# Norm seams taken one token half at a time, neighbourhood scores in four quarter matmuls, filter network on both row halves

## What was changed

Three things are changed. The norm seams: the squares are kept per token half in a given order; the last fills of a stage before a norm go through half 0 first; the sum and the root of half 0 are issued in the producing stage, before its last fill or its last four; and the first weight split of `ffn_1` and `ffn_2` moves into the stage ahead. The neighbourhood scores: four 64x64 matmuls on the quarters of the array for each row of queries, in place of two 128x128 matmuls whose operand is half zeros; heads are placed in another order in the weights, and the operand with zeros and its four transfers go away. The filter network: its second layer fills both row halves, the third layer takes one column half from each row half, and GpSimd adds the squared filters, which are then summed by one set of matmuls. Some semaphores are shared in place of their own.

```diff
-    def __init__(self, pg):
+    def __init__(self, pg, order):
         m = Mem(pg.big, M_H, M_PARTS)
         self.sums, self.buf = m(2, HALF), m(2, HALF)
-        self.x = pg.x
+        self.x, self.order = pg.x, order
+        self.first = [order.index(v) for v in ((0, 0), (0, 1))]
+        self.last = [order.index(v) for v in ((KT - 1, 0), (KT - 1, 1))]
         self.squared, self.added = pg.shared_sem("norm_squares", 2 * KT), pg.shared_sem("norm_added", 2 * KT - 2)
+    def adds_below(self, i):
+        return i - sum(f < i for f in self.first)
     def square(self, e, i):
-        tile, s = divmod(i, 2)
-        if i >= 4:
-            self.added.wait(e, i - 3)
-        dst = self.sums[:, s, :] if i < 2 else self.buf[:, s, :]
+        (tile, s), a = self.order[i], self.adds_below(i)
+        if i in self.first:
+            dst = self.sums[:, s, :]
+        else:
+            dst = self.buf[:, a % 2, :]
+            if a >= 2:
+                self.added.wait(e, a - 1)
         e.activation(dst, self.x[:, tile, s * HALF:(s + 1) * HALF], ACT.Square).then_inc(self.squared.sem, 1)
     def add(self, e, i):
-        s = i % 2
+        (_, s), a = self.order[i], self.adds_below(i)
+        if i in self.first:
+            return
         self.squared.wait(e, i + 1)
-        if i >= 4:
-            self.added.wait(e, i - 3)
-        e.tensor_tensor(self.sums[:, s, :], self.sums[:, s, :], self.buf[:, s, :], ALU.add).then_inc(self.added.sem, 1)
+        if a:
+            self.added.wait(e, a)
+        e.tensor_tensor(self.sums[:, s, :], self.sums[:, s, :], self.buf[:, a % 2, :], ALU.add).then_inc(self.added.sem, 1)
+    def summed(self, e, s):
+        self.squared.wait(e, self.last[s] + 1)
+        self.added.wait(e, self.adds_below(self.last[s]) + 1)
+class Roots:
+    def __init__(self, pg, squares, rs):
+        self.pg, self.squares, self.rs = pg, squares, rs
+        self.ms, self.rt = pg.shared_sem("norm_sums", 2), pg.shared_sem("norm_roots", 2)
+        squares.roots = self
+    def sum(self, e, s, bank):
+        self.squares.summed(e, s)
+        e.matmul(bank, self.pg.ones, self.squares.sums[:, s, :], start=True, stop=True).then_inc(self.ms.sem, 1)
+    def root(self, e, s, bank):
+        v = self.rs[:, s, :]
+        self.ms.wait(e, s + 1)
+        self.pg.achain(e)(e.activation(v, bank, ACT.Ln, bias=self.pg.eps[:, 0:1], scale=1.0 / D))
+        e.activation(v, v, ACT.Exp, scale=-0.5).then_inc(self.rt.sem, 1)
 class SplitNorm:
...
     def sums(self, e):
-        for s in range(2):
-            e.matmul(self.pg.ps[:, s, :], self.pg.ones, self.squares.sums[:, s, :], start=True, stop=True).then_inc(self.ms.sem, 1)
+        self.of_half.sum(e, 1, self.pg.ps[:, 5, :])
     def roots(self, e):
-        rs = self.rs
-        for s in range(2):
-            self.ms.wait(e, s + 1)
-            last = e.activation(rs[:, s, :], self.pg.ps[:, s, :], ACT.Ln, bias=self.pg.eps[:, 0:1], scale=1.0 / D)
-        self.pg.achain(e)(last)
-        for s in range(2):
-            e.activation(rs[:, s, :], rs[:, s, :], ACT.Exp, scale=-0.5).then_inc(self.rt.sem, 1)
+        self.of_half.root(e, 1, self.pg.ps[:, 5, :])
     def take_high(self, e, s):
...
-    pg.squares = squares = Squares(pg)
+    half_of = lambda g, q: divmod(q, 2) if g < NG - 1 else divmod(q, 2)[::-1]
+    place = [half_of(g, q) for g in range(NG) for q in range(fills)]
+    pg.squares = squares = Squares(pg, [(2 * (i // fills) + t, s) for i, (t, s) in enumerate(place)])
+    early = pg.ps[:, (f0 + NG * fills) % 8, :]
     def sync(e):
         if act is None:
...
                             mm.then_inc(pg.ps_full, 1)
             for q in range(2 if g == 0 and act is not None else 0, fills):
-                t, s = divmod(q, 2)
+                t, s = place[fills * g + q]
                 f = f0 + fills * g + q
+                if f == f0 + NG * fills - 1:
+                    pg.bank_free(e, f + 1)
+                    squares.roots.sum(e, 0, early)
                 pg.bank_free(e, f)
                 bank = pg.ps[:, f % 8, :]
                 for k in range(KT):
...
             for q in range(fills):
                 i = fills * g + q
+                if i == NG * fills - 2:
+                    e.wait_ge(pg.ps_full, f0 + fills * (NG - 1))
+                    squares.weights_high(e)
+                if i == NG * fills - 1:
+                    squares.roots.root(e, 0, early)
...
                 f = f0 + fills * g + q
                 e.wait_ge(pg.ps_full, f + 1)
                 evac(e, 2 * g + t, s, pg.ps[:, f % 8, :], (s * HALF, (s + 1) * HALF)).then_inc(pg.ps_free, 1)
-                if fills * g + q >= 4:
-                    squares.add(e, fills * g + q - 2)
+                squares.add(e, fills * g + q)
+                if fills * g + q == NG * fills - 2:
+                    squares.weights_low(e)
             if g + 2 < NG:
                 weights(g + 2)
...
+    total, w22 = e3, scr[:, 1, 0:P]
...
                 e.wait_ge(s_rd, 1)
             for s in range(2):
-                mm = e.matmul(pg.ps[0:64, 4 + s, :], w1[0:HY_F] if layer == 0 else w2[r64],
+                mm = e.matmul(pg.ps[parts[layer], 4 + s, :], w1[0:HY_F] if layer == 0 else w22[r64],
...
                                   start=True, stop=True)
                 mm.then_inc(f_rd, 1)
-            if c:
-                sq_rd.wait(e, c)
+            if c == NCH:
+                sq_rd.wait(e, 1)
+                added.wait(e, NCH - 1)
                 for o in range(2):
                     for d in range(2):
-                        mm = e.matmul(pg.ps[:, 6 + o, 0:256], pg.ones, scr[:, (c - 1) % 2, 512 * o + 256 * d:512 * o + 256 * d + 256],
-                                      start=(c == 1 and d == 0), stop=(c == NCH and d == 1))
+                        mm = e.matmul(pg.ps[:, 6 + o, 0:256], pg.ones, total[:, 512 * o + 256 * d:512 * o + 256 * d + 256],
+                                      start=(d == 0), stop=(d == 1))
                 mm.then_inc(ss_rd.sem, 1)
             if c % 2:
                 yield 1
...
-                ss_rd.wait(e, c - 1)
-            e.activation(scr[:, c % 2, :], HT[:, c % 2, :], ACT.Square).then_inc(sq_rd.sem, 1)
+            if c >= 3:
+                added.wait(e, c - 2)
+            e.activation(scr[:, c % 2, :] if c else total, HT[:, c % 2, :], ACT.Square).then_inc(sq_rd.sem, 1)
...
-    return {"stored": vector_stored, "sync_load": sync_load, "sync_store": sync_store, "tensor": tensor, "scalar": scalar, "vector": vector}
+    def pool(e):
+        for c in range(NCH):
+            if c:
+                sq_rd.wait(e, c + 1)
+                if c >= 2:
+                    added.wait(e, c - 1)
+                e.tensor_tensor(total, total, scr[:, c % 2, :], ALU.add).then_inc(added.sem, 1)
+            yield 3
...
+    pg.stage(name=name, sync=lambda e: sync(e, scaled), tensor=lambda e: of_half.sum(e, 1, bank),
+             scalar=lambda e: of_half.root(e, 1, bank), vector=vector)
...
     norm = SplitNorm(pg, scale, shift, pg.h_parts[0], pg.h_parts[1], pg.ffn_input)
-    pg.squares = squares = Squares(pg)
+    stage_ahead = pg.squares
+    pg.squares = squares = Squares(pg, [(i % KT, i // KT) for i in range(2 * KT)])
...
     half = lambda s: slice(s * HALF, (s + 1) * HALF)
+    early = pg.ps[:, (first_fill[NS - 1] + 2 * KT - f0) % NB, :]
+    def place(n, q):
+        return squares.order[q] if n == NS - 1 else divmod(q, 2)
+    def first_high(e):
+        pg.weights(e, g0)
+        e.activation(SH[:, 0, :], pg.slots[g0 % 2][:, 0:2048], ACT.Copy).then_inc(high.sem, 1)
+    def first_low(e):
+        high.wait(e, 1)
+        e.tensor_tensor(SL[:, 0, :], pg.slots[g0 % 2][:, 0:2048], plain(SH[:, 0, :]), ALU.subtract).then_inc(split.sem, 1)
+    stage_ahead.weights_high, stage_ahead.weights_low = first_high, first_low
     def over_steps(e, step):
...
                 ff = first_fill[n] + q
+                if n == NS - 1 and q == 12:
+                    e.wait_ge(pg.ps_free, ff - 1)
+                    squares.roots.sum(e, 0, early)
...
                 for q in range(16):
+                    if q == 12:
+                        squares.roots.root(e, 0, early)
                     e.wait_ge(pg.ps_free, first_fill[n] + q + 1)
                     squares.square(e, q)
-        take_high(0, 0)
+        norm.take_high(e, 0)
         norm.roots(e)
-        norm.take_high(e, 0)
         norm.take_high(e, 1)
         if mod:
             row_loaded.wait(e, 16)
...
             modulate(mods(n)[1], i)
-        take_low(0, 0)
...
     def pool(e):
         e.wait_ge(pg.stage_done, 3 * k_at)
-        e.memset(QD[0:64, :, :, 64:128], 0.0)
-        e.memset(QD[64:128, :, :, 0:64], 0.0).then_inc(tables.sem, 1)
         e.dma_start(table, pg.d["na_bias"]).then_inc(moved.sem, 16)
         proj.landed(e, "nqk")
-        for t in range(2):
-            for hh in range(2):
-                r = slice(64 * hh, 64 * hh + 64)
```

(106 more changed lines are left out.)

39 lines of the change are left out of this document (21 added, 18 removed).

## The computation

```python
def rms_norm(x, gain=None):
    xf = x.astype(F32)
    y = xf * lax.rsqrt(jnp.mean(xf * xf, axis=-1, keepdims=True) + NORM_EPS)
...
# second block
        y = jnp.concatenate([y_ssd, y_na, y_ml, y_hy], axis=-1) @ w_out[l]
        x = x + g1 * y
        h = rms_norm(x) * (1 + sc2) + sh2
        x = x + g2 * ((jax.nn.silu(h @ ffn_w_gate[l]) * (h @ ffn_w_up[l])) @ ffn_w_down[l])
    return rms_norm(x, final_norm_g)
...
# neighbourhood attention, 4 heads of 64, 8 rows of 64 keys for each row of 64 queries
        s = jnp.einsum('bhrqd,bhrkud->bhrqku', qb, kb).astype(F32) * scale + bias.astype(F32)
        s = jnp.where(valid[:, None, :], s, -jnp.inf)
...
# Hyena filters
    h = jnp.sin(freq[0] * (feats @ w1.astype(F32) + b1.astype(F32)))
    h = jnp.sin(freq[1] * (h @ w2.astype(F32) + b2.astype(F32)))
    h = (h @ w3.astype(F32)).reshape(L, HY_ORDER, 2, HY_CH)
...
    return h * lax.rsqrt(jnp.sum(h * h, axis=(0, 2), keepdims=True) + NORM_EPS)
```

## Where the time went without the edit

| | before |
|---|---|
| time, median of 3 runs | 3742.67 us (3731.52 to 3749.08) |
| profiled execution, its own time | 3744.54 us |
| its span | 3742.9 us |
| PE busy | 3433.6 us (92%) |
| DVE busy | 1750.2 us (47%) |
| ACT busy | 974.2 us (26%) |
| POOL busy | 153.8 us (4%) |

### Profiler output for the unedited kernel

How to read it: one execution, slowest core, us unless ns; L and a number is a source line. 1 busy time by engine, 2 the same in 40 slices (tenths; PEclk the granted TensorE clock), 3 DMA queues, 4 the chain that set the end, 5 groups by cost and what they waited for, 6 DMA issues and landing times. The chain is left out here.

```text
span 3742.9 us, 39802 instructions
## 1 busy us (share of the span) xinstructions
PE 3433.6 (92%) x15608; PEld 2582.2 (69%) x15608; DVE 1750.2 (47%) x2949; ACT 974.2 (26%) x1612; POOL 153.8 (4%) x272
## 2 busy tenths in 40 slices
PE   7999988887999999999997988897787999999997
PEld 4476544445787788888886876674465778888886
DVE  5547445445133444444447543453846344343335
ACT  2326522222322321111113232532211231111112
POOL 3100000000100000000000011010000000000000
PEclk8999998895999999999998999998798999999998
DMA  5430000001433132222222132133223111111111
GB/s 215 164 124 12 20 23 12 23 1 37 144 96 129 51 102 80 88 78 78 88 69 93 42 94 86 51 120 111 89 90 140 40 57 50 51 45 45 56 45 45
DMA packets 75771, 279.51 MB, mean 75 GB/s; under 512 B 10583, under 2 KB 30039, under 8 KB 58104
## 3 DMA queue, kind: packets, MB, share of 16 engines
q1 hardware_dynamic: 37048, 166.63, 13.1%
q0 software_dynamic: 21936, 102.66, 7.6%
q10 hardware_dynamic: 16656, 8.42, 1.3%
HBM read 246.11 MB, written 31.59 MB: 74 GB/s over the span
## 5 line engine op out<-in xcount | busy, mean ns | idle before, releaser
L2091 PE MATMUL banks<-input_parts,weight_parts 128*128 128x512 f32 x1344 | 522.8, 389 | 0.0
L2092 PE MATMUL banks<-input_parts,weight_parts 128*128 128x512 f32 x1344 | 522.8, 389 | 0.0
L2093 PE MATMUL banks<-input_parts,weight_parts 128*128 128x512 f32 x1344 | 522.8, 389 | 0.0
L2165 DVE TENSOR_TENSOR before_split<-before_split,banks 128x512 f32<-128x512 f32 x88 | 60.6, 688 | 557.1 <-PE banks L2093 556.9
L2174 DVE SCALAR_TENSOR_TENSOR x<-banks,parameters,x 128x512 f32<-128x512 f32 x352 | 254.8, 748 | 113.7 <-PE banks L2093 113.2
L2093 PEld LDWEIGHTS banks<-input_parts,weight_parts 128*128 128x128 f32 x1344 | 252.3, 188 | 52.4
L2091 PEld LDWEIGHTS banks<-input_parts,weight_parts 128*128 128x128 f32 x1344 | 252.3, 188 | 52.4
L2092 PEld LDWEIGHTS banks<-input_parts,weight_parts 128*128 128x128 f32 x1344 | 252.3, 188 | 52.4
L2091 PE MATMUL banks<-hidden_parts,weight_parts 128*128 128x512 f32 x704 | 273.9, 389 | 0.0
L2092 PE MATMUL banks<-hidden_parts,weight_parts 128*128 128x512 f32 x704 | 273.9, 389 | 0.0
L2093 PE MATMUL banks<-hidden_parts,weight_parts 128*128 128x512 f32 x704 | 273.9, 389 | 0.0
(11 more groups left out here) (540 smaller groups left out, 5698.3 us busy)
## 6 DMA issues: line engine op xcount, KB each, us to landing
weight_ring<-in_w_gu SPq DMA_DIRECT2D x44, 1024.0 KB, 4.8
weight_ring<-in_mod_w POOLq DMA_DIRECT2D x24, 1024.0 KB, 5.3
weight_ring<-in_w_down SPq DMA_DIRECT2D x22, 1024.0 KB, 4.8
weight_ring<-in_w_merge SPq DMA_DIRECT2D x24, 512.0 KB, 3.7
weight_ring<-in_dft SPq DMA_DIRECT2D x12, 1024.0 KB, 5.0
x<-in_x_t POOLq DMA_DIRECT2D x2, 4096.0 KB, 18.9
weight_ring<-in_w_ada_rest POOLq DMA_DIRECT2D x8, 1024.0 KB, 5.3
weight_ring<-in_w_hgrn SPq DMA_DIRECT2D x8, 1024.0 KB, 4.9
```

The source lines that it names most:

```text
L2091: e.matmul(bank, w_hi, hi, start=(k == 0), stop=False)
L2092: e.matmul(bank, w_hi, lo, start=False, stop=False)
L2093: mm = e.matmul(bank, w_lo, hi, start=False, stop=(k == len(terms) - 1))
L2165: e.tensor_tensor(a, a, pg.ps[:, (ff + 1 - f0) % NB, :], ALU.mult).then_inc(pg.ps_free, 2)
```

## On the chip

The edit hardly moved the run time (-0.36%).

| | before | after |
|---|---|---|
| median of 20 runs | 3744.84 us (3731.52 to 3752.15) | 3731.87 us (3724.80 to 3740.59) |
| ratio after / before | | 0.9964, 95% interval 0.9956 to 0.9972 |
| profiled execution, its own time | 3744.54 us | 3740.59 us |
| PE busy | 3433.6 us | 3414.1 us |
| POOL busy | 153.8 us | 169.6 us |

The kernel is 13 us faster, where 53 us were forecast. The forecast gave a chance of 0.93 to a gain of over 0.5%; the measured gain is 0.36%, and its whole interval lies within 0.5%. The profiled execution of after is the slowest of its 20, so the two spans differ by 4 us only; the traces are therefore read stage by stage, and the total is taken from the ratios.

The account below looks back on a forecast made before the run. TensorE, busy 92% of the span, was taken to bound the kernel. Seams 28 us, quarters 17, operand wait 6 and filter network 6 made 57 us, or 3686; with a little taken back, 3690 us, range 3668 to 3713.

Parts of the forecast that it names:

- the seams alone: Four norm seams: half 0 summed and rooted ahead cuts TensorE's idle time, 28 us for the four.
- the scores with their transfers: Neighbourhood attention: quarters cut the scores from 34.5 to about 17 us, minus 17; fewer transfers cut the operand wait, minus 6.
- the filter network: First stage: seven eighths of 24.9 us of sums go and the third layer overlaps; only minus 6 us counted.
- 3690 took 4 us of that back: Whole kernel: the sum gave 3686 us; a little was taken back for early roots that delay the last squares.
- named GpSimd's seven adds only as a risk: First stage: GpSimd's adds might hold it up some 15 us; with quarters running serially, about 3765 us; slower overall: 0.02.
- The quarters run four at a time, as forecast: Neighbourhood scores: if rows and columns overlap together, four quarters take the time of one full matmul; scores about 17 us.
- TensorE's 17 us come off the time: Neighbourhood scores: their fall from 34.5 to about 17 us was counted in full as minus 17 us of kernel time.
- The step that fewer transfers shorten the wait for operands: Neighbourhood scores: the 10.3 us wait for operands shrinks as four scattered transfers go, minus 6 us.
- should each give about the same: Seams into the projections, second feed-forward and final norm: each gives about the 7 us of the seam read closely.

## Looking back

### Why the prediction was wrong

It forecast 3690 us and 53 us of gain. The kernel did get faster, by a quarter of that; two of the three parts gained less than forecast, and the third cost time. The parts by runs, in us of the kernel before, each known to some 6 to 9 us: the seams alone -20.6 (forecast -28), the scores with their transfers -13.5 on top of them (forecast -23), the filter network +20.6 on top of both (forecast -6), together -13.5 where -57 stood (3690 took 4 us of that back).

**Main cause: the new filter network makes the kernel 20.6 us slower.** With it put back alone, the changed kernel goes from 3731.9 to 3713.6 us, from a ratio of 0.9964 to 0.9909 to the kernel before. The step that failed counted TensorE's saved matmuls as a gain of 6 us and named GpSimd's seven adds only as a risk. Two things cost there.

First, the tables arrive late. The filter network's first matmul waits for its tables (features and weights). The second and third layers take their weights in four transfers where there were two, so the last is issued at 3.61 us, behind the 4096 KB of x issued at 3.13 us, where it was issued ahead of x before. The first filter matmul starts at 18.3 us instead of 10.2. With x held back until the tables have landed it starts at 11.7 us, the first projection, the matmul that follows the first stage, starts 6.9 us earlier, and the kernel gets 6.4 us back. The forecast had no term for the loads of this stage.

Second, GpSimd's adds of the squared filters stand on the path. With these sums back on TensorE, and x held back, the kernel takes 3712.2 us instead of 3726.8 (11.6 us by the ratios), though the sums then cover 23.0 us of TensorE in place of 1.9. Before the change TensorE set the pace of the stage (it was busy 69.5 of the 71 us from the third layer's first matmul to the input sums) and VectorE waited for it; in the changed kernel it is the other way round. A row of the waits of before (us in total, times, longest):

```profile
DVE work L782 <- PE banks L734: 19.7, 5, 5.0
```

and two of after:

```profile
PE banks L779 <- DVE work L829: 22.1, 4, 7.5
...
DVE work L829 <- PE banks L779: 5.5, 2, 3.3
```

So TensorE's saved time was worth something only until VectorE became the limit, and GpSimd's adds lengthen VectorE's work and GpSimd's own. In the timeline of after, start, duration and instruction:

```profile
67.50 2.81 DVE L840 TENSOR_TENSOR work<-work 128x512 f32<-128x512 f32 x1
...
87.08 2.79 POOL L859 TENSOR_TENSOR work<-work 128x1024 f32<-128x1024 f32 x1
...
87.58 3.36 DVE L980 CUSTOM_DVE_ANT_0 work<-work 128x1024 f32<-128x1024 f32 x1
...
94.75 1.21 DVE L980 CUSTOM_DVE_ANT_0 work<-work 128x1024 f32<-128x1024 f32 x1
...
97.80 0.69 DVE L840 TENSOR_TENSOR work<-work 128x512 f32<-128x512 f32 x1
```

The reduction that starts beside the wide add takes 3.36 us and ends 1.1 us after it; the same with GpSimd idle takes 1.21 us. All sixteen take 32.4 us in place of 28.1, and the subtraction that takes 0.69 us alone goes up to 2.81 us. With x held back, taking GpSimd's adds out brings VectorE's reductions, subtractions and additions of this stage from 50.9 to 39.9 us, and the first projection starts 9.4 us earlier. The groups of after:

```profile
L980 DVE CUSTOM_DVE_ANT_0 work<-work 128x1024 f32<-128x1024 f32 x16 | 32.4, 2075 | 0.0
...
L859 POOL TENSOR_TENSOR work<-work 128x1024 f32<-128x1024 f32 x7 | 17.8, 2540 | 15.0 <-ACT work L802 15.0
...
L840 DVE TENSOR_TENSOR work<-work 128x512 f32<-128x512 f32 x8 | 10.6, 1329 | 0.3
```

The Trainium skill, SBUF — State Buffer, section "Who interferes with whom", says that a VectorE instruction with two SBUF inputs contends with a GpSimd instruction that reads SBUF, and that the port pair they share is an exclusive lock. The trace agrees closely: the add's remainder of 2.3 us and the 1.21 us of the reduction alone make 3.5 us, where 3.36 us were measured. Besides, the wide adds stand in GpSimd's order between those of the input squares, and ScalarE, which may be only two squares ahead, waits for them: its input squares wait 16.4 us for GpSimd, where they waited 5.2 us before and do so again with the wide adds taken out. TensorE's wait of 5.5 us for GpSimd's last add is no measure of this, as 4.6 us of it stay without the wide adds.

The row halves of the third layer do overlap: its records cover 16.6 us where they covered 27.1. They were worth what is left: with tables on time and no GpSimd adds the first projection starts at 107.3 us, ahead of the 110.4 to 114.5 us of the kernels with the old network. So from 110.4 us with the old network to 123.6 us with the new one it is 6.9 us of late tables and 9.4 us of GpSimd's adds, less 3.1 us of row halves. By the ratios of the two whole kernels (0.9916 and 0.9909, intervals overlap) the gain of the row halves is not told from nothing.

**The quarters run four at a time, as forecast, and the loop hardly gets shorter.** These are the neighbourhood scores, four 64x64 matmuls in place of two full ones. The forecast's step was that TensorE's 17 us come off the time. They came off the records (34.5 to 18.9 us), and from the first scores to the last values the loop still took 94.9 us after 96.8 us. One row of queries in the timeline, TensorE before (the scores, then the transposes called the turn, then the values):

```profile
2400.29 1.02 PE L2904 MATMUL banks<-work 128*128 128x512 f32 x2
...
2401.15 0.60 PE L2912 MATMUL banks<-parameters,work 128*128 128x128 f32 x4
...
2401.59 1.06 PE L2922 MATMUL banks<-work 128*128 128x128 f32 x8
...
2403.18 1.02 PE L2904 MATMUL banks<-work 128*128 128x512 f32 x2
...
2404.03 0.60 PE L2912 MATMUL banks<-parameters,work 128*128 128x128 f32 x4
```

and TensorE and ScalarE after:

```profile
2400.59 1.09 PE L2941 MATMUL banks<-work 64*64 64x512 f32 x8
...
2401.61 0.66 PE L2951 MATMUL banks<-parameters,work 128*128 128x128 f32 x4
...
2402.65 0.73 ACT L3000 ACTIVATE work<-work 128x512 f32<-128x512 f32 x1 [2.17 <-DVE work L2987]
...
2403.50 0.60 ACT L3007 ACTIVATE work<-banks 128x512 f32<-128x512 f32 x1
2403.68 0.60 PE L2951 MATMUL banks<-parameters,work 128*128 128x128 f32 x4
...
2404.57 1.13 PE L2961 MATMUL banks<-work 128*128 128x128 f32 x8 [0.29 <-ACT work L3015]
```

Before, a full score matmul holds TensorE for 0.86 us (2400.29 to 2401.15) and there are two in a row of queries: 1.72 us in a period of 5.77. After, a set of four quarters holds it for 1.02 us, in a period of 5.74 us (2400.59 to 2406.33). The 0.70 us saved are spent by the turn of the second step, which holds TensorE for 0.89 us where it was 0.44, and by short waits and gaps around it: the values wait for ScalarE's copies (2403.50), which stand behind an exponential (2402.65) that can't start until the scores of the whole row have come. With ScalarE's copies placed ahead of the exponential, and nothing else, the period is 5.22 us, the loop takes 87.8 us in place of 94.9, and the kernel is 7 us faster by the ratios. So the gain was there, and was turned into a new wait. The Trainium skill, TensorEngine Tiling (Array Packing), section "The Solution", has 64x64 as four independent tiles; the trace agrees, with 1.02 us for four against 0.86 us for one full matmul.

The step that fewer transfers shorten the wait for operands was sound: 10.3 to 5.7 us, 4.6 where 6 were forecast. With the 1.9 us of the loop they make 6.5 us, while the runs give the scores 9 to 13.5 us; the rest was not traced.

**The seams: the mechanism held in three of four, and in two of them with the size forecast.** 28 us were forecast, 7 for each of four, from one seam that was read closely, and with the seams alone changed the kernel got 20.6 us faster. In the traces, from the end of a stage's last fill to the first matmul of the next, the seams into the two feed-forward networks went from 11.0 to 4.1 us each, and the one to the final norm from 8.8 to 4.0 us up to its first scaling. The one into the projections went only from 20.3 to 17.9 us. That makes 21 us. The failed step was that the other three "should each give about the same". The timeline of after at the seam into the projections:

```profile
2028.07 2.08 PE L526 MATMUL banks<-work,parameters 128*128 128x512 f32 x2 [6.62 <-DVEq L3844]
...
2031.55 1.06 ACT L2534 ACTIVATE ring_parts<-weight_ring 128x1024 fp32r<-128x1024 f32 x1 [7.16 <-DMA weight_ring<-in_w_rows]
2032.72 1.23 DVE L2542 TENSOR_TENSOR ring_parts<-weight_ring,ring_parts 128x1024 fp32r<-128x1024 f32 x1 [4.35 <-ACT ring_parts L2534]
...
2036.60 1.23 DVE L2542 TENSOR_TENSOR ring_parts<-weight_ring,ring_parts 128x1024 fp32r<-128x1024 f32 x1 [1.20 <-ACT ring_parts L2534]
2037.74 5.38 DVE L575 SCALAR_TENSOR_TENSOR x<-x,parameters,work 128x512 f32<-128x512 f32 x8
2038.53 5.36 ACT L565 ACTIVATE mix_high<-x,parameters 128x512 fp32r<-128x512 f32 x8 [1.96 <-DVE x L575]
```

The root of half 0 was ready at 2021.2 us. The scaling (2037.74) follows three weight splits on VectorE, and those follow a weight load that is issued only when the stage before has ended, at 2028.05 us, and lands at 2031.5 us. The row of waits read for this seam, 10.8 us for ScalarE's rounding, named the last link. In the changed kernel what holds it are the load and the splits behind it; before, VectorE still waited 3.4 us for the roots after the splits. This is read from the traces and was not tried by a run.

What stays open: the first stage shows 13 us of the filter network's 20.6 against the kernel that differs in it alone, and the rest is within the intervals and the spread of single executions. The recurrence stage (`hgrn`), which the change doesn't touch, took 408.1 us in the trace of before, 410.0 in that of after and 400.8 in that of the kernel with x held back, at granted clocks of 0.93, 0.91 and 0.95.

### What to carry to other kernels

Work taken off the busiest engine is worth what the stage around it lets through: read there who is waited for once that engine has less to do, and reorder the engine that takes its place, as ScalarE's copies here. An idle engine is no free place for adds: GpSimd's 17.8 us of them cost this kernel 9.4 us in the first stage and 11.6 us by the ratios, by holding up VectorE's instructions and the adds behind them on GpSimd. At the start of a program, small tables go ahead of the bulk load, and splitting them can put the last one behind it. Seams are priced one by one, each back from the wait's last link to the load at its root.

### What the runs showed of the hardware

Rows and columns of the array overlap together in fp32: four 64x64 matmuls of 512 columns hold TensorE for 1.02 us, 1.2 times the 0.86 us of a full one. A reduction of two 128x1024 operands on VectorE takes 1.21 us with GpSimd idle and 3.36 us when it starts just behind a 128x1024 add on GpSimd. A load of 4096 KB issued 0.5 us ahead of a small one held up the first matmul, which needs the small one, by 6.6 us (18.3 us against 11.7 with the large load held back). In the first stage of after, each of four sets of 32 matmuls of 2 columns took 6.98 or 6.99 us at a granted clock of 0.99 (46 to 124 us), while before the four sets took 6.83, 3.63, 4.14 and 6.83 us, the last three in a stretch with a granted clock of 0.75 (45 to 115 us): the granted clock of a stretch alone didn't tell how fast its short matmuls ran.
